# Four shared 16 KB places, first loads one stage ahead, and M from two shifts and two copies

**Profile.** The page is one execution under the profiler, slowest core; times in us unless marked ns, Lnnn a source line. Parts: engine busy times, 40 slices in busy tenths (PEclk is TensorE's granted clock), DMA queues, the critical chain, the costliest instruction groups (busy, mean ns, idle before and its releaser), DMA issues. The chain is left out here.

```text
span 3820.7 us, 42809 instructions
## 1 busy us (share of the span) xinstructions
PE 3488.4 (91%) x17364; PEld 2836.7 (74%) x17364; DVE 1715.2 (45%) x2508; ACT 1101.7 (29%) x1854; POOL 517.0 (14%) x630
## 2 busy tenths in 40 slices
PE   7968699899999998999999899999998699779997
PEld 6854378688888876888888687777676588668886
DVE  3246544544444467444444434232232477543333
ACT  4212432211111113111111133333243466432222
POOL 1706000000000002000000012101111266011211
PEclk9989899899999999999999999999999799789998
DMA  3110032511111123111111134243322434231120
GB/s 85 50 52 1 28 110 83 176 45 49 50 50 50 50 89 126 47 42 47 48 50 50 35 127 161 94 133 113 101 90 78 132 101 111 91 115 61 60 67 23
DMA packets 214340, 293.27 MB, mean 77 GB/s; under 512 B 24576, under 2 KB 155160, under 8 KB 212096
## 3 DMA queue, kind: packets, MB, share of 16 engines
q1 hardware_dynamic: 199472, 248.84, 21.7%
q0 software_dynamic: 10192, 32.71, 2.2%
q10 hardware_dynamic: 4480, 8.98, 0.6%
HBM read 226.20 MB, written 66.25 MB: 77 GB/s over the span
## 5 line engine op out<-in xcount | busy, mean ns | idle before, releaser
L120 PE MATMUL bank<-n_hi,gate_up_lo 128*128 128x512 f32 x1408 | 547.8, 389 | 0.0
L122 PE MATMUL bank<-n_hi,gate_up_hi 128*128 128x512 f32 x1408 | 547.7, 389 | 0.0
L121 PE MATMUL bank<-n_lo,gate_up_hi 128*128 128x512 f32 x1408 | 547.7, 389 | 0.0
L1427 DVE TENSOR_TENSOR ff_acc<-ff_acc,bank 128x1024 f32<-128x1024 f32 x352 | 418.4, 1218 | 27.8 <-PE bank L122 4.1
L1415 DVE TENSOR_TENSOR ff<-silu,bank 128x512 f32<-128x512 f32 x88 | 60.5, 688 | 624.4 <-PE bank L122 611.2
L122 PEld LDWEIGHTS bank<-n_hi,gate_up_hi 128*128 128x128 f32 x1408 | 264.3, 188 | 54.9
L120 PEld LDWEIGHTS bank<-n_hi,gate_up_lo 128*128 128x128 f32 x1408 | 264.3, 188 | 54.9
L121 PEld LDWEIGHTS bank<-n_lo,gate_up_hi 128*128 128x128 f32 x1408 | 264.3, 188 | 54.8
L120 PE MATMUL bank<-down_hi,ff_lo 128*128 128x512 f32 x704 | 276.8, 393 | 17.0 <-DVE ff_acc L1427 8.5
L121 PE MATMUL bank<-down_lo,ff_hi 128*128 128x512 f32 x704 | 275.5, 391 | 0.0
L122 PE MATMUL bank<-down_hi,ff_hi 128*128 128x512 f32 x704 | 275.2, 391 | 0.0
(11 more groups left out here) (357 smaller groups left out, 7182.1 us busy)
## 6 DMA issues: line engine op xcount, KB each, us to landing
pw_stage<-in_w_in SPq DMA_DIRECT2D x56, 512.0 KB, 4.7
ff_stage<-in_w_gate SPq DMA_DIRECT2D x44, 512.0 KB, 4.0
ff_stage<-in_w_up SPq DMA_DIRECT2D x44, 512.0 KB, 5.4
ff_stage<-in_w_down SPq DMA_DIRECT2D x44, 512.0 KB, 3.4
x_ring<-in_x SPq DMA_DIRECT2D x16, 512.0 KB, 3.6
x_res<-in_x SPq DMA_DIRECT2D x16, 512.0 KB, 3.6
h<-x_res ACTq DMA_DIRECT2D x16, 512.0 KB, 2.6
z<-h SPq DMA_DIRECT2D x16, 512.0 KB, 4.3
```

The lines of the kernel that those rows point to most:

```text
L120: e.matmul(out, lhs[1], rhs[0], start=first, stop=False)
L121: e.matmul(out, lhs[0], rhs[1], start=False, stop=False)
L122: return e.matmul(out, lhs[0], rhs[0], start=False, stop=last)
L1427: e.tensor_tensor(both, both, banks[pair][:, :, :], ALU.add).then_inc(*added.up())
```

**Timings so far.**

| what | before |
|---|---|
| time, median of three | 3829.55 us |
| the profiled execution: its own time | 3822.41 us |
| the profiled execution: span | 3820.7 us |
| TensorE matmul busy | 3488.4 us, 91% of the span |
| VectorE busy | 1715.2 us, 45% |
| ScalarE busy | 1101.7 us, 29% |
| GpSimd busy | 517.0 us, 14% |
| mean granted TensorE clock | 0.956 |
| moved by DMA | 293.27 MB, 77 GB/s over the span |

**Reference program.**

```python
def first_block(x, ...):                     # 16 meta tokens + 2048 tokens
    proj = rmsnorm(h) @ w_in
    ys = s5_mixer(proj[..., :512], ...)      # complex state-space scan
    yp = pool_mixer(proj[..., 512:], ...)
    h = h + concat(rmsnorm(ys), rmsnorm(yp)) @ w_out
    n2 = rmsnorm(h)
    h = h + (silu(n2 @ w_gate) * (n2 @ w_up)) @ w_down
    return rmsnorm(h)[:, 16:]

def second_block(x, p, ...):
    h = layer_norm(x, ...)
    aq, ak, av, ag, gq, gk, gv, gg, glr = split(h @ w_in)
    att = chunk_band_attention(aq, ak, av, rel_bias) * silu(ag)
    o = gla_chunked(gq, gk, gv, log_sigmoid(glr @ w_gla_gate + b) / 16)
    gla = rmsnorm_per_head(o) * silu(gg)
    r = alpha * h + concat(att, gla) @ w_out
    r = r + sigmoid(r @ w_ple_gate + b_ple) * (p @ w_ple)
    return layer_norm(r, ...)
```

**Modification.** Four places of 16 KB a partition are allocated on the right side of the on-chip memory, each under two types, and used by feed forward, projection, attention and output block in turn. The projection's first weights and first tile are loaded in the feed forward. The first head's q, k and v are loaded during the projection's last block, whose stores go through the SP queue instead of GpSimd's. The first five pieces of the output weights and the first tile of `mix` are loaded in the attention's last head, whose output is stored in four parts. The output block passes the remaining weights through six places instead of two. Attention starts after a quarter of the first head's splitting. `M` is built by two shifted DMA copies a side, one ScalarE copy and one VectorE copy. The negated bias table moves from VectorE to ScalarE, and its two DMAs move from GpSimd's queue to SP's.

```diff
+    def across(self, engine):
+
+        sem = self.ctx.enter_context(self.nc.semaphore(f"{engine}_across{self.n_sems}"))
+        self.n_sems += 1
+        return Signal(sem, 0, 16)
...
+    def quarter(self, i):
+
+
+        plain = self.sb(self.ctx, f"quarter{i}", [P, 4, D], F32, "right")
+        self.rounded.append(self.nc.alloc_sbuf_tensor_at(
+            f"quarter{i}_rounded", [P, 4, D], F32R, offset=self.nc.sbuf_top))
+        return plain
...
+        quarters = [c.quarter(i) for i in range(2)]
         with ExitStack() as keep:
             acc = c.sb(keep, "ff_acc", [P, HT, D])
             leave = Leaving(c, keep, acc)
-            feed_forward(c, leave, acc)
-            p = project(c, leave)
-        band_attention(c, p)
-        output_block(c)
+            first = feed_forward(c, leave, acc, quarters)
+            quarters += [c.quarter(i) for i in (2, 3)]
+            p, heads = project(c, leave, quarters, first)
+        begun = band_attention(c, p, quarters, heads)
+        output_block(c, quarters, begun)
...
-            for s in range(CH):
+            for s in range(2):
                 e.dma_start(Mp[H * s:H * (s + 1), :, side, H * s:P],
                             K[H * side:H * (side + 1), :, 0:P - H * s]).then_inc(*landed.up())
...
+            e.wait_ge(*rel_in(1))
+            e.activation(ext[:, 0:flat_n], last(0, flat_n), ACT.Copy, scale=-1.0).then_inc(
+                *ext_made.up())
...
+                if n == 4:
+                    e.wait_ge(*m_zero(1))
+                    e.wait_ge(*k_made(1))
+                    intra(e, 1, m2_in)
+                    e.wait_ge(*m_in(2))
+                    e.wait_ge(*m2_in(2))
+                    e.activation(tab["M"][32:64, :, 32:P], tab["M"][0:32, :, 0:P - 32],
+                                 ACT.Copy).then_inc(*m_32.up())
...
+            e.wait_ge(*m_32(1))
+            e.tensor_copy(tab["M"][64:P, :, 64:P], tab["M"][0:64, :, 0:64]).then_inc(*m_64.up())
...
+def first_weights(t, piece):
+
+    c0 = BLOCKS[0][1]
+    return t["w_in_2"][0].rearrange("(k p) c -> p k c", p=P)[:, 2 * piece:2 * piece + 2, c0:c0 + W5]
...
-        z = c.sb(st, "z2", [P, 3, D])
-        wst = c.sb(st, "ff_stage", [P, 3, D])
+        z, wst = (x[:, 0:3, :] for x in quarters)
...
+                if J == NJ + 4:
+                    e.wait_ge(*leave.h2_st[0](1))
+                    e.wait_ge(*z_turned(32))
+                    e.dma_start(z[:, 2, :], c.h2[0:P, :]).then_inc(*first[4].up())
+                    for piece in (2, 3):
+                        e.dma_start(z[:, piece - 2, :].rearrange("p (k c) -> p k c", k=2),
+                                    first_weights(t, piece)).then_inc(*first[piece].up())
+            e.wait_ge(*gu_low(LAST + 1))
+            for piece in range(2):
+                e.dma_start(wst[:, piece, :].rearrange("p (k c) -> p k c", k=2),
+                            first_weights(t, piece)).then_inc(*first[piece].up())
...
-        w_hi = c.sb(st, "pw_hi", [P, 2, KT, W5], F32R)
-        w_lo = c.sb(st, "pw_lo", [P, 2, KT, W5], F32R)
+        w_hi, w_lo = ([c.rounded[i][:, :, :].rearrange("p a (b c) -> p (a b) c", c=W5)
+                       for i in two] for two in ((2, 0), (3, 1)))
...
+                    if n == 0:
+                        continue
...
                     e.dma_start(hr[:, r % 2, :], c.h2[r0:r0 + P, :]).then_inc(*h2_in[r % 2].up())
+                elif what == "product" and at[0] == n_last:
+                    n, m = at
+                    cnt = number["product", n, m]
+                    if m == 1:
+                        for x in range(2):
+                            e.wait_ge(*out_st[x]((n_out - 1 - x) // 2 + 1))
+                        e.wait_ge(*product(ends[n - 1]))
+                        for y, name in enumerate(("q", "k")):
+                            for x in range(2):
+                                e.dma_start(quarters[2][AD * x:AD * (x + 1), 2 * y:2 * y + 2, :].rearrange(
+                                    "p a b -> p (a b)"), p[name][0:AD, :]).then_inc(*heads[0].up())
+                        e.dma_start(quarters[3][:, 0:2, :].rearrange("p a (m c) -> p (a m) c", c=P),
+                                    p["v"][:, 0:P].rearrange("(m p) c -> p m c", p=P)).then_inc(
+                            *heads[1].up())
+                    e.wait_ge(*out(ring["product", n, m] + 1))
+                    e.dma_start(destination(n, m), o_sb[:, cnt % 2, :]).then_inc(
+                        *last_st[cnt % 2].up())
...
+                    if n == 1 and piece == 0:
+                        e.wait_ge(*w_low(4))
+                        e.wait_ge(*h_turned(2))
...
-        q_src = c.sb(st, "q_src", [P, TOK])
-        k_src = c.sb(st, "k_src", [P, TOK])
-        q_st = c.sb(st, "q_stack", [P, 2, TOK], F32R)
-        k_hi = c.sb(st, "k_hi", [P, 2, TOK], F32R)
+        q_src, k_src = (quarters[2][:, 2 * y:2 * y + 2, :].rearrange("p a b -> p (a b)")
+                        for y in range(2))
+        q_st, k_hi = (x[:, :, :].rearrange("p (i a) b -> p i (a b)", i=2)
+                      for x in c.rounded[0:2])
...
+            load_bias(0, 1)
             load_head(0)
-            load_bias(0, 1)
             load_bias(1, NHEAD - 1)
...
+                if u == n_units - NT:
+                    e.wait_ge(*k_low(4 * NHEAD - 4))
+                    e.wait_ge(*q_low(4 * NHEAD - 4))
+                    e.wait_ge(*v_low(2 * NHEAD - 4))
+                    for j in range(5):
+                        e.dma_start(quarters[2 + j // 4][:, j % 4, :], output_weights(c.t, j)
+                                    ).then_inc(*begun[0].up())
+                if u >= n_units - NT + 8 and u % 4 == 3:
+                    hp, g = NHEAD // 2 - 1, (u - (n_units - NT + 8)) // 4
+                    ms = slice(4 * g, 4 * g + 4)
+                    e.wait_ge(*att_out(8 * hp + 4 + g + 1))
+                    e.dma_start(mix[4 * g * P:4 * (g + 1) * P, hp * P:(hp + 1) * P].rearrange(
+                        "(m p) c -> p m c", p=P), o[:, hp % 2, ms, :]).then_inc(
+                        *(mix_st if g == 0 else att_st[hp % 2]).up())
+                    if g == 2:
+                        for x in range(2):
+                            e.wait_ge(*att_st[x](2 - x))
+                        e.wait_ge(*mix_st(1))
+                        e.dma_start(quarters[3][:, 1, :], mix[0:P, :]).then_inc(*begun[1].up())
+            e.wait_ge(*att_st[1](4))
...
-            for n in range(4):
-                split_first(n)
+            split_first(0)
             for u in range(n_units + 5):
+                if 1 <= u <= 3:
+                    split_first(u)
...
+        o_hi = [c.rounded[k // 4][:, k % 4, :] for k in range(KT)]
...
+        spare = (2, 3, 4, 6, 7, 5)
+        place = (0, 1) + spare + spare + spare[:4]
+
+        def raw(j):
+            return quarters[2 + place[j] // 4][:, place[j] % 4, :]
-        r = c.sb(st, "r_ring", [P, NR, D])
-        g = c.sb(st, "ple_g", [P, 2, W5])
-        bp, lg, lb = (c.sb(st, f"row_{n}", [P, D]) for n in ("b_ple", "ln_g", "ln_b"))
+        r = quarters[2]
+        bp, lg, lb = (quarters[3][:, x, :] for x in range(3))
+        g = quarters[3][:, 3, :].rearrange("p (h c) -> p h c", h=2)
...
+            def load(j):
+                if j == 7:
+                    e.wait_ge(*m_turned(2))
+                elif j >= 8:
+                    e.wait_ge(*w_low(j - 6 + 1))
+                e.dma_start(raw(j), output_weights(t, j)).then_inc(*w_in[(j - 2) % 6].up())
+
+            load(5)
+            load(6)
+            fetch_mix(1)
+            load(7)
+            fetch_r(0)
+            fetch_r(1)
+            for j in range(8, NWP):
+                load(j)
+                if j == 9:
+                    fetch_p(0)
+                    fetch_p(1)
+            for name, row, at in (("b_ple", bp, 4), ("ln_g", lg, 5), ("ln_b", lb, 6)):
+                e.wait_ge(*w_low(occupant(at) + 1))
+                e.dma_start(row, row_source(c, name)).then_inc(*rows_in.up())
```

More of the change, by code:

```diff
@@ L1259, in feed_forward @@
         f_lo = c.sb(st, "ff_lo", [P, 2, HALF], F32R)
-        sil = c.sb(st, "silu", [P, 2, W5])
-        ff = c.sb(st, "ff", [P, 2, W5])
+        sil, ff = (x[:, 3, :].rearrange("p (a b) -> p a b", a=2) for x in quarters)
         gate = t["w_gate"][0].rearrange("(k p) f -> p k f", p=P)
@@ L1271, in feed_forward @@
         leave.events()
+        first = [c.across("sp") for _ in range(5)]
         per_slot = (3, 3, 2)
@@ L1580, in gla_order, with project @@
     return at
-def project(c, leave):
+def project(c, leave, quarters, first):
     t, bank, banks, ident = c.t, c.bank, c.banks, c.ident
@@ L1632, in project @@
         leave.events()
+        heads = [c.across("sp") for _ in range(2)]
+        last_st = c.loads(2)
+        raw0 = [quarters[i][:, x, :].rearrange("p (k c) -> p k c", k=2)
+                for i, x in ((1, 0), (1, 1), (0, 0), (0, 1))]
         r_high, = c.events("act", 1)
```

(60 more changed lines are left out.)

157 lines of the change are left out of this document (81 added, 76 removed).

**Outcome.** Change in run time: -1.2%.

The kernel after the change takes 3781.93 us, the median of four executions between 3775.31 and 3797.85, beside 3827.6 us for the kernel before in the same job. The ratio of the times is 0.9879, 95% interval [0.9832, 0.9925]: 45.7 us or 1.2% less. Single times of the kernel before fall into two groups some 20 us apart and those of the changed kernel spread as widely, so a median depends on the mix: the profiled execution after the change is its longest (own time 3797.85 us, span 3796.1 us), that of the kernel before is of its shorter ones (span 3820.7 us).

What follows compares the result with a forecast made beforehand. TensorE, busy 91% of the span, was taken to bound the kernel, leaving gains only at four idle seams: 4, 11, 20 and about 30 us, sum 65, to 3765; less 3 for colliding loads, 3768 us, between 3748 and 3790.

Steps and rivals of the forecast that it cites:

- The reason: Whole kernel: TensorE, busy 91% of the span, leaves gains only at four seams where it idles; 65 us in sum.
- The tables stage: Building `M`: six of eight shifted copies go (9.2 us), two engine copies come in (about 5.5 us); 4 us gained.
- The start of the projection: First weights already present, so four splits begin about 4.5 us earlier, back to back, tiles following at once; 11 us gained.
- The start of attention: Load wait nearly goes, three quarters of splitting move behind first scores, barrier and bias load stay; 20 us gained.
- The output block: Five weight pieces present, six places: first eight ready in about 10 us, later loads overlap products; about 30 us gained.
- The step that failed: Whole kernel: the seams' gains summed to 65 us, taking the time to 3765 us before the discount.
- loads that collide: Discount on the summed seam gains for colliding loads: 3 us.
- The rival: Last projection block: eight stores stall 10 us each behind head loads in SP's queue, 3845 us; slower by over 0.5%: 0.02.

Runs made afterwards that it cites:

- the operands in step: Changed kernel with 992 bytes left free above the four shared places and 480 ahead of the projection's own buffers: 3756.8 us, ratio to before 0.9791.

**Why the prediction was right, and where its sum was off.**

The forecast was 3768 us between 3748 and 3790, faster by over 0.5%; 3781.93 us were measured. The direction and its reason hold, the sum was too good by 14 us.

**The reason holds.** TensorE stood idle at four seams between stages, because loads and splits ended there. The main cause of the gain is that these seams became 70.1 us shorter in the traces. Two parts of that are shown by experiment. With the first loads of attention and output block alone issued behind the barrier again, everything else of the change kept, ScalarE waited 17.28 us for k once more, the two seams grew by 22.8 us and the profiled execution by 21.4 us (3817.5 instead of 3796.1, the scan as long in both). With the new tables code alone in the kernel before, that stage took 35.7 us instead of 45.0. The other 38 us, the projection's start and what the order of the splits and the six places bring at the last two seams, are read from the traces and were not run alone.

**The four terms.** The tables stage was put at 4 us and gave 9.0. The forecast counted what ScalarE's queue spends on issuing copies. But before, the stage ended with the landing of the last shifted copies, 8.6 and 9.3 us after they were issued, for which the SP queue waited 7.5 us; the four that are left land 3.4 to 4.7 us after their issue. The copies that replace the rest, put at about 5.5 us, took 4.0: ScalarE 2.76 us for its 3072 elements and VectorE 1.22 us for 2048, as long as it takes to subtract 1024. The Trainium skill, "VectorE: DVE Perf Modes", section "Mode 2×_2P — use both read ports for one tensor", says that a float32 copy within the on-chip memory can make two results a cycle and a two-operand subtraction cannot; the trace agrees, 2048 elements in the 1.22 us that 1024 take. Half of the turned tables are now also evicted ahead of the DMA issues. The start of the projection was put at 11 us and gave 9.0: the turning of the second hidden tile still waits 5.86 us on TensorE, by the trace for the first tile's low part, which VectorE makes only behind the four weights. The start of attention was put at 20 us and gave 26.7: besides the wait for k, the stretch from the first split to the first exponential halved, from 10.6 to 5.3 us. The output block was put at 30 us and gave 25.4. Here the forecast took it that the gate weights end the seam. They are ready 34.0 us earlier (3341.57 against 3375.61), but the first gate comes only 29.2 us earlier, because TensorE idles 13.43 us for the third tile of `mix` (19.26 us before). That load stands in the in-order SP queue behind row loads that wait for the gate weights' places; no run moved it. Put together the terms were 65 us and the seams gave 70.1, with single terms off by 2 to 7 us, two up and two down.

**The step that failed** is the one from the seams to the sum, "65 us, to 3765", with 3 us off for loads that collide. It took for granted that all other stretches stay as they were. They didn't: 45.6 us came back in the profiled execution, 40.3 of them from two causes that are no collisions of loads.

The first is shown by experiment. The shared places start at addresses that are out of step with the other operand of the products, which means not a multiple of 1 KB away from it, and those products then stand 229 to 235 ns apart instead of 227. This cost most of 14.2 us in the projection and 4.6 us in the output block. With the places moved by 992 bytes only the output block recovered (430.8 us from first gate to end, as before the change); with 480 bytes more ahead of the projection's buffers the projection fell from 783.6 to 774.2 us as well, and the kernel took 3756.8 us, 0.9791 of the kernel before. The same displacement put into the kernel before, with nothing of the change, cost 18.1 us in the projection (13.5 against a second profile of that kernel) and 4.0 us in the output block.

The second is the scan, which took 134.5 us instead of 113.0 in the profiled execution, at a granted clock of 0.76 instead of 0.93. It comes and goes between executions: among the eight profiled executions of these kernels the clock came to its upper level for the rest of the scan 16 to 17 us after its start in five, with scans of 111.5 to 113.0 us, and 70 us after it in three, with 134.5 to 134.7. Of the changed kernel's four times, 3775.31, 3776.12, 3787.73 and 3797.85 us, the profiled one is the highest; the mean granted clock of the four is 0.966, 0.966, 0.961 and 0.958. So this part is not a fixed price of the change, but neither is it settled what decides it: all three long scans were in kernels with the changed tables stage, two others with that stage had short ones, and no execution of the kernel before that took 3840 us or more was profiled.

Of the remaining 5.3 us, 4.2 lie in attention, where three quarters of the first head's splitting now stand among the first scores; that this is the cause was not run alone.

That 3781.93 us lies within 3748 to 3790 owes something to luck: the seams gave 5 us more than was counted, which hid part of what came back, and one of the four executions, of 3797.85 us, lies outside the range.

**The rival**, stores of the last projection block stalling behind the head loads in the in-order queue, to 3845 us, did not come about. The last seven steps between evictions took 45.8 us before and 46.7 after, and 45.9 with the operands in step.

**What to carry to other kernels.**

Read a seam's price from the wait that ends it on the engine that stands idle: the output block's gate weights looked like the end of the seam, and TensorE was waiting for a tile of `mix` whose load stood behind others in the queue. Then check the stretches that the change should not touch: here 70 us were won and a third to two thirds of it handed back there. When buffers move, also compare the start-to-start distance of unchanged matmuls, since 2 to 8 ns on each of thousands cost more than one of the seams brought. An early load pays most where nothing else can be done behind the barrier: 15.9 us at the start of attention, 6.9 us at the output block, where many pieces follow.

**What the runs showed of the hardware.**

A 128x512 matmul on rounded float32 operands starts 227 ns after the one ahead, at a granted clock of 1.00, in rows of products whose two operands' starts are a multiple of 1 KB apart, and 229 to 235 ns after it when they are 32, 448 or 480 bytes away from that. All of these are starts of whole buffers, and slices within a buffer start 512 bytes or 2 KB apart; other distances were not tried. The Trainium skill, "SBUF — State Buffer", section "A bandwidth-pool intuition that's wrong (but worth ruling out)", gives the load of the stationary operand a second, independent read port beside the moving operand's. By that the starts should not matter to each other; the measurement differs, 227 against 229 to 235 ns, and decides.

The scan's short matmuls kept TensorE busy for 54 of 61 us, from 286 to 347 us in one execution, and the clock stayed at its lower level of 1.2 GHz all that time. In another execution of nearly the same program TensorE did 252 matmuls instead of 150 in that same window, at a granted clock of 0.96.
